# Tokens of a mixture of experts by index, gates through memory, and up weights in two transfers

**Profiler page.** How to read it: one execution, slowest core, us unless ns; L and a number is a source line. 1 busy time by engine, 2 the same in 40 slices (tenths; PEclk the granted TensorE clock), 3 DMA queues, 4 the chain that set the end, 5 groups by cost and what they waited for, 6 DMA issues and landing times.

```text
span 2068.8 us, 31479 instructions
## 1 busy us (share of the span) xinstructions
PE 2011.5 (97%) x13197; PEld 1195.2 (58%) x13197; DVE 970.1 (47%) x1731; ACT 415.5 (20%) x917; POOL 60.9 (3%) x63
## 2 busy tenths in 40 slices
PE   8989999999998999999999999999999999999997
PEld 5675997465754334322333233365689945669973
DVE  2564899736744000000000000147769984847676
ACT  2464100123552000000101001052420002331001
POOL 0021000000110000000000000100000000000000
PEclk9999999999999999999999999999999999999999
DMA  6223976355306999999999999936467642445430
GB/s 243 96 113 124 364 277 233 147 211 194 145 31 275 406 424 414 414 424 412 424 412 424 424 425 422 374 136 260 160 277 285 271 178 79 133 195 202 163 143 31
DMA packets 70614, 536.02 MB, mean 259 GB/s; under 512 B 10113, under 2 KB 10625, under 8 KB 28385
## 3 DMA queue, kind: packets, MB, share of 16 engines
q1 hardware_dynamic: 53824, 474.28, 57.0%
q10 hardware_dynamic: 13968, 50.86, 6.4%
q0 software_dynamic: 2672, 8.78, 1.2%
HBM read 528.25 MB, written 7.75 MB: 259 GB/s over the span
## 4 chain that ended last, share of the span: by engine, by line
PE 79%; DVE 12%; DMA 5%; ACT 2%; issue 1%; POOL 0%; DVEq 0%; SPq 0%; ACTq 0%
PE ps L91 79%; DVE ring L91 7%; DMA ring<-in_moe 4%; DVE transposed L91 2%; ACT ring L91 1%; DVE natural L91 1%; DVE ada_chunks L91 1%; DMA ring<-in_ada 1%; DVE stat L91 1%; DVE z L91 0%; POOL ring L91 0%; ACT natural L91 0%; DVE residual L91 0%; ACT L91 0%; ACT z L91 0%
## 5 line engine op out<-in xcount | busy, mean ns | idle before, releaser
L91 PE MATMUL ps<-ring 128*32 128x512 f32 (+8 forms) x5968 | 875.3, 443 | 20.7 <-DMA ring<-in_moe 9.0
L91 PEld LDWEIGHTS ps<-ring 128*128 128x128 f32 (+4 forms) x5968 | 467.0, 151 | 363.2 <-issue 334.8
L91 PE MATMUL ps<-ring,transposed 128*128 128x384 f32 (+3 forms) x1344 | 461.3, 498 | 2.0 <-DVE transposed L91 1.3
L91 PEld LDWEIGHTS ps<-ring,transposed 128*128 128x128 f32 x1344 | 250.8, 190 | 183.7 <-issue 60.9
L91 PE MATMUL ps<-ring,z 128*32 128x512 f32 (+4 forms) x1718 | 326.7, 580 | 0.3 <-ACT z L91 0.3
L91 DVE TENSOR_TENSOR z<-z,ps 128x256 f32<-128x256 f32 (+4 forms) x80 | 34.6, 433 | 621.9 <-ACT z L91 601.1
L91 DVE TENSOR_TENSOR ring<-ring 128x512 f32<-128x512 f32 (+3 forms) x320 | 275.8, 862 | 17.3 <-ACT ring L91 0.8
L91 PEld LDWEIGHTS ps<-ring,z 128*32 128x32 f32 (+3 forms) x1718 | 110.2, 129 | 194.5 <-issue 191.7
L91 PE MATMUL ps<-natural,ring 128*128 128x128 f32 (+1 forms) x1472 | 174.6, 275 | 0.6 <-DVE natural L91 0.6
L91 PEld LDWEIGHTS ps<-natural,ring 128*128 128x128 f32 x1472 | 169.6, 192 | 1.2 <-DVE natural L91 1.1
L91 ACT COPY z<-ps 128x256 f32<-128x256 f32 (+6 forms) x112 | 47.0, 419 | 506.5 <-PE ps L91 494.6
(11 more groups left out here) (167 smaller groups left out, 1107.2 us busy)
## 6 DMA issues: line engine op xcount, KB each, us to landing
ring<-in_moe SPq DMA_DIRECT2D x87, 2048.0 KB, 20.3
ring<-in_moe SPq DMA_DIRECT2D x90, 1024.0 KB, 18.6
ring<-in_ffn_up SPq DMA_DIRECT2D x66, 1024.0 KB, 7.0
ring<-in_w_in SPq DMA_DIRECT2D x25, 1536.0 KB, 7.4
ring<-in_ffn_down SPq DMA_DIRECT2D x33, 1024.0 KB, 6.8
ring<-in_ada ACTq DMA_DIRECT2D x55, 512.0 KB, 6.1
ada_chunks<-in_ada ACTq DMA_DIRECT2D x38, 512.0 KB, 6.6
ring<-in_w_out SPq DMA_DIRECT2D x12, 1536.0 KB, 7.7
```

The lines of the kernel that those rows point to most:

```text
L91: self.ins = None if self.book.counting else op(*args, **kw)
```

**Old kernel.**

| | us |
|---|---|
| time, median of 3 (lowest, highest) | 2070.57 (2069.88, 2073.33) |
| the profiled execution's own time | 2070.1 |
| its span | 2068.8 |
| TensorE matmul busy | 2011.5 (97%) |
| VectorE busy | 970.1 (47%) |
| ScalarE busy | 415.5 (20%) |
| GpSimd busy | 60.9 (3%) |

**Reference program.**

```python
def moe_swiglu(x, router_w, router_b, w1, w3, w2):
    logits = (x @ router_w + router_b).astype(jnp.float32)
    top_v, top_i = lax.top_k(logits, TOP_K)
    top_p = jax.nn.softmax(top_v, axis=-1)
    gate = jnp.sum(jax.nn.one_hot(top_i, N_EXPERTS, dtype=jnp.float32) * top_p[..., None], axis=-2)
    out = jnp.zeros_like(x)
    for e in range(N_EXPERTS):
        out = out + gate[..., e:e + 1] * swiglu(x, w1[e], w3[e], w2[e])
    return out

def second_block(x, c, ...):
    for l in range(DEPTH):
        mod = (c_act @ ada_w[l] + ada_b[l])[:, None, :]
        sh1, sc1, g1, sh2, sc2, g2 = jnp.split(mod, 6, axis=-1)
        h = rmsnorm(x, norm_mix_g[l]) * (1.0 + sc1) + sh1
        ...
        x = x + g1 * (mix @ w_out[l])
        h = rmsnorm(x, norm_ffn_g[l]) * (1.0 + sc2) + sh2
        f = (jax.nn.silu(h @ ffn_w1[l]) * (h @ ffn_w3[l])) @ ffn_w2[l]
        x = x + g2 * f
    return rmsnorm(x, final_g)
```

**Modification.** Five things change. Each up transfer of 2 MB becomes two of 1 MB, the first with rows 0 to 3 of eight row blocks and the second with the rest, each with a signal of its own; in memory a partition's run is then 4 KB twice instead of 16 KB once. The normed tokens are stored plainly, and not the tokens but their numbers are scattered by row; the rows of an expert are then read by an indirect transfer. The second tile is normed after the expert order instead of ahead of the logits. The gates of layer 0 go through memory as those of layer 1 do. At the end the second tile's sum is closed ahead of the first tile's scaling.

```diff
@@ -2083,7 +2086,8 @@
     ro_sm = stat[:, 48:48 + NT]
     mw = Carve(row_mem)
     rx_row, rx_chosen, rx_first, rx_of, rx_gate = mw(NE, NT), mw(NE, NT), mw(NE, NT), mw(4), mw(2, NT)
-    sent = nc.dram_tensor("tokens_sent", (ROW_AT[LAST] + CAP[LAST], D), F32, kind="Internal").ap()
+    plain = nc.dram_tensor("tokens_plain", (SEQ, D), F32, kind="Internal").ap()
+    holders = nc.dram_tensor("token_of_row", (ROW_AT[LAST] + CAP[LAST], NUMBER_COLS), I32, kind="Internal").ap()
     made = nc.dram_tensor("tokens_made", (ROW_AT[LAST], D), F32, kind="Internal").ap()
 
     def expert_tokens(x, k):
@@ -2140,8 +2144,6 @@
         dve.part("route")
         dve.wait_ge("route.parts")
         dve(V.tensor_copy, rt_parts, ps[:, 4, 0:SEQ]).then_inc("route.parts.kept")
-        dve_natural("ffn1", 1)
-        dve.part("route")
         dve.wait_ge("route.logits")
         for i in range(NT):
             dve(V.scalar_tensor_tensor, out=ro_L[:, i, :], in0=ps[:, 5, NE * i:NE * i + NE], scalar=stat[:, i:i + 1],
@@ -2163,6 +2165,8 @@
         dve(V.tensor_tensor, ro_tmp, ro_one, spread(C("slots")[:, 0:NE], 1, NE), ALU.mult)
         dve(V.tensor_reduce, ro_idx, ro_tmp, AXX, ALU.add)
         dve(V.tensor_scalar, order_i, ro_idx, float(NPIECE), None, ALU.mult).then_inc("route.order")
+        dve_natural("ffn1", 1)
+        dve.part("route")
         dve.wait_ge("route.places")
         dve(V.tensor_tensor, ro_pv, ps[:, 4, 0:2 * NE].rearrange("p (i e) -> p i e", i=NT), ro_sel, ALU.mult)
         dve(V.tensor_scalar, ro_pv, ro_pv, -1.0, None, ALU.add)
@@ -2187,8 +2191,10 @@
             dve(V.tensor_tensor, ro_tmp, ro_one, spread(ro_ex[:, i, :], 1, NE), ALU.mult)
             dve(V.tensor_reduce, ro_gate[:, :, i], ro_tmp, AXX, ALU.add)
         dve.then_inc("route.gates")
+        dve.wait_ge("rows.plain1")
 
     def act_route():
+        act_plain()
         act.part("route")
         act.wait_ge("route.shifted")
         act(S.activation, ro_ex, ro_ex, ACT.Exp).then_inc("route.exp")
@@ -2213,10 +2219,11 @@
             else:
                 sp.until(freed, value)
             src = d["moe"][p if book.counting else order[x] + p]
-            if (n, part) == (0, "up"):
+            if part == "up":
                 by_half = lambda ap: ap[:, at].rearrange("p (h k n) -> p h k n", h=2, k=2)
-                sp.load(by_half(piece(n))[:, :, 0], by_half(src)[:, :, 0], "first", "moe.first")
-                sp.load(by_half(piece(n))[:, :, 1], by_half(src)[:, :, 1], f"{part}{n % RING_PIECES}", f"moe.{part}{n}")
+                for half in range(2):
+                    sp.load(by_half(piece(n))[:, :, half], by_half(src)[:, :, half], f"{('first', 'up')[half]}{n % RING_PIECES}",
+                            f"moe.{('first', 'up')[half]}{n}")
             else:
                 sp.load(piece(n)[:, at], src[:, at], f"{part}{n % RING_PIECES}", f"moe.{part}{n}")
         for n in range(len(PIECES) + 1):
@@ -2259,7 +2266,12 @@
         dve(V.tensor_reduce, rx_of[:, 0:2], by_token(rx_row), AXX, ALU.max)
         dve(V.tensor_reduce, rx_of[:, 2:4], by_token(rx_row), AXX, ALU.add)
         dve(V.tensor_tensor, rx_of[:, 2:4], rx_of[:, 2:4], rx_of[:, 0:2], ALU.subtract)
-        dve(V.tensor_copy, row_i[:, 0:4], rx_of).then_inc("rows.sent")
+        dve(V.tensor_copy, row_i[:, 0:4], rx_of)
+        dve(V.tensor_reduce, rx_first[:, 0, 0:1], C("tri"), AXX, ALU.add, negate=True)
+        for i in range(NT):
+            dve(V.tensor_scalar, number_i[:, i, :], C("ones")[:, 0:NUMBER_COLS], rx_first[:, 0, 0:1], float(P * (i + 1)),
+                ALU.mult, ALU.add)
+        dve.then_inc("rows.sent")
 
     def dve_rows_back():
 
@@ -2286,21 +2298,31 @@
             dve(V.scalar_tensor_tensor, out=h[:, i, :], in0=xn[:, i, :], scalar=rx_gate[:, c, i:i + 1], in1=h[:, i, :],
                 op0=ALU.mult, op1=ALU.add).then_inc(f"rows.added{c}{i}")
 
+    def act_plain():
+
+        act.part("rows")
+        for i in range(NT):
+            act.wait_ge(f"ffn1.natural{i}")
+            act.load(plain[i * P:(i + 1) * P, :], xn[:, i, :], "plain", f"rows.plain{i}")
+
     def pool_send():
 
-        pool.wait_ge("rows.sent", "ffn1.natural0", "ffn1.natural1", "sent.zero")
+        pool.wait_ge("rows.sent", "rows.zero")
         for c in range(2):
             for i in range(NT):
-                pool.move_rows(sent, row_i[:, 2 * c + i:2 * c + i + 1], xn[:, i, :], None, "sent", f"rows.sent{c}{i}")
+                pool.move_rows(holders, row_i[:, 2 * c + i:2 * c + i + 1], number_i[:, i, :], None, "sent", f"rows.sent{c}{i}")
+        pool.wait_ge("rows.sent11")
+        for k, x in enumerate(BY_ROWS):
+            n, at = CAP[x], ROW_AT[x]
+            pool.load(holder_i[0:n, k, :], holders[at:at + n, :], "holders", f"rows.holders{k}")
 
     def pool_rows(x):
-        n, at = CAP[x], ROW_AT[x]
-        k = BY_ROWS.index(x)
+        n, k = CAP[x], BY_ROWS.index(x)
         if k < 2:
-            pool.wait_ge("rows.sent11", *(f"mo.gather{y}1" for y in PICKED))
+            pool.wait_ge(f"rows.holders{len(BY_ROWS) - 1}", "rows.plain1", *(f"mo.gather{y}1" for y in PICKED))
         else:
             pool.wait_ge(f"mo.gather{BY_ROWS[k - 2]}1")
-        pool.load(rows_at(x)[0:n, :], sent[at:at + n, :], f"rows{k % 2}", f"mo.rows{x}")
+        pool.move_rows(rows_at(x)[0:n, :], None, plain, holder_i[0:n, k, 0:1], f"rows{k % 2}", f"mo.rows{x}")
 
     def pool_store(x):
         y, at = mo_y[lane(x)], ROW_AT[x]
@@ -2338,9 +2360,7 @@
 
     def sp_zero_rows():
 
-        for x in BY_ROWS:
-            at = ROW_AT[x]
-            sp.load(sent[at:at + CAP[x], :], d["zeros"][0:CAP[x], :], "sent_zero", "sent.zero" if x == BY_ROWS[-1] else f"sent.zero{x}")
+        sp.load(holders, d["no_token"], "rows_zero", "rows.zero")
         sp.load(made[0:1, :], d["zeros"][0:1, :], "made_zero", "made.zero")
 
     def pe_mo_gather(x):
@@ -2456,11 +2476,8 @@
 
         x, w, jobs = WAVES[g]
         pe.part("mo")
-        if g == 0:
-            pe.wait_ge("moe.first")
-        else:
-            for _, _, _, block, _ in jobs:
-                pe.wait_ge(f"moe.up{PIECES.index((x, block // 2))}")
+        for _, _, _, block, _ in jobs:
+            pe.wait_ge(f"moe.first{PIECES.index((x, block // 2))}")
         if w == 0:
             pe.wait_ge(f"mo.gather.done{x}0")
         pe.wait_ge(f"mo.hid{g - 2}" if g > 1 else "ple1.kept0")
@@ -2472,8 +2489,8 @@
                 if g:
                     pe_mo_turn(g - 1)
                 pe_mo_aux(2 * g)
-                if g == 0:
-                    pe.wait_ge("moe.up0")
+                for _, _, _, block, _ in jobs:
+                    pe.wait_ge(f"moe.up{PIECES.index((x, block // 2))}")
         pe.key = "moe_waves"
         pe.then_inc(f"mo.up{g}")
 
...
@@ -2812,47 +2829,23 @@
             dve(V.tensor_scalar, o, mod[:, at:at + 8], 1.0, None, ALU.add)
             dve(V.tensor_tensor, o, o, s2(name), ALU.mult).then_inc(f"{('mixb', 'ffnb')[e]}{l}.modulation")
 
-    def dve_adapt_gates():
-
-        dve.part("adapt")
-        for g, at in enumerate((16, 40)):
-            dve(V.tensor_copy, ad_rep[:, 8 * g:8 * g + 8, :], spread(mods[:, at:at + 8], 2, P))
-        dve.then_inc("adapt0.rep")
-
-    def pe_adapt():
-
-        pe.part("adapt")
-        pe.wait_ge("adapt0.rep")
-        for q in range(4):
-            pe.wait_ge("ple1.sig4", "ple1.sig5")
-            for e in range(4):
-                mm(ps[:, 4 + q, e * P:(e + 1) * P], ad_rep[:, 4 * q + e, :], C("ident"))
-            pe.then_inc(f"adapt0.spread{q}")
-
-    def act_adapt():
-        act.part("adapt")
-        for q in range(4):
-            act.wait_ge(f"adapt0.spread{q}")
-            act(S.copy, gates_flat[:, 512 * q:512 * q + 512], ps[:, 4 + q, :])
-        act.then_inc("adapt0.gates")
-
-    def sp_adapt_out():
-
-        sp.wait_ge("adapt1.mod")
-        gates = mods[:, 48:96].rearrange("p (g n) -> p g n", g=2)[:, :, 16:24]
+    def sp_adapt_out(l):
+
+        sp.wait_ge(f"adapt{l}.mod")
+        gates = mods[:, 48 * l:48 * l + 48].rearrange("p (g n) -> p g n", g=2)[:, :, 16:24]
         for g in range(2):
-            sp.load(gate_rows[g].rearrange("(c p) -> p c", p=P), gates[:, g], "gate_rows", f"adapt1.rows{g}",
+            sp.load(gate_rows[g].rearrange("(c p) -> p c", p=P), gates[:, g], "gate_rows", f"adapt{l}.rows{g}",
                     allow_slow_non_contiguous=True)
 
-    def sp_adapt_back():
-
-        sp.wait_ge("adapt1.rows0", "adapt1.rows1", "mixb1.h11")
+    def sp_adapt_back(l):
+
+        sp.wait_ge(f"adapt{l}.rows0", f"adapt{l}.rows1", "mixb1.h11" if l else "ple1.mul5")
         for g in range(2):
-            sp.load(gates2[:, g, :], gate_rows[g:g + 1].to_broadcast([P, D]), "gates", f"adapt1.gates{g}")
+            sp.load(gates2[:, g, :], gate_rows[g:g + 1].to_broadcast([P, D]), "gates", f"adapt{l}.gates{g}")
 
     def banks_read(l):
 
-        return ("adapt0.gates",) if l == 0 else tuple(f"mixb1.h{i}{q}" for i in range(NT) for q in range(2))
```

(27 more changed lines are left out.)

**Forecast.** The prediction saw the expert stage bound by nearly always busy TensorE and full DMA engines together. Costs of 14 us against gains of 9.0 us gave near 2076 us, shifted to 2078 us by a lower queue rate; range 2060 to 2115 us.

**Outcome.** Run time went up by 0.55%.

The changed kernel takes 2081.68 us (median of 5 runs, 2081.31 to 2086.82) against 2070.57 us before: a ratio of 1.0055, with a 95% interval of 1.0044 to 1.0066. It is 11.1 us slower. The execution that was profiled is the one of 2086.8 us. It was already 2.9 us late at the last sum ahead of the router, with a mean granted clock of 0.98 in the first 200 us where before had 1.00.

What follows compares the result with a forecast made beforehand.

Steps and rivals of the forecast that it cites:

- the slower bytes: Expert stage: 182 MB of larger transfers in 4 KB runs take 451 us instead of 433 us, 18 us more.
- loads run ahead at the stage's end: End of the expert stage: about 4 us of the 18 us hide where loads are ahead of TensorE, leaving 14 us.
- the earlier landing: Expert stage: an up piece's first 1 MB lands about 2.5 us before the whole, shortening the last such wait as much.
- the lower rate of a queue alone: Expert stage: part of the lower rate of 4 KB packets alone in one queue may add, shifting 2076 to 2078 us.
- The rate of 404 GB/s: Expert stage: the 87 larger transfers, 182 MB, move at 404 GB/s instead of 421, taking 451 us instead of 433 us.
- The strongest way to the other side: Expert stage: 4 KB packets keep 421 GB/s in a long filled queue, giving 2062 us; faster by over 0.2% had 0.30.
- Fewer bytes in the stage: Expert stage: one MB less is written, a gain of 2.5 us.
- The expert order sooner: Expert stage: the expert order is known 0.4 us sooner, a gain.
- The gates through memory: Second block: sixteen small gate products go, taken as half of a 3.81 us group, a gain of 1.9 us.
- The end: Kernel's end: VectorE closes the second tile before scaling the first and is done about 1.7 us earlier.

**Why the prediction was right in its direction and low in its size.**

The prediction said 2078 us, within 2060 to 2115 us, and slower the likeliest; measured were 2081.7 us against 2070.6 us before.

**The main cause.** The up weights of the experts move in runs of 4 KB instead of 16 KB, and the DMA engines, full in that stage before and after, need more time for the same bytes. The split alone, put in the kernel before, costs 16.9 us. With the two transfers kept and only their runs lengthened to 8 KB by another layout, the changed kernel falls from 2081.68 to 2071.88 us. With one transfer and runs of 8 KB it takes 2073.26 us, and with one transfer and runs of 16 KB, which leaves the four other changes alone, 2068.23 us.

A time per MB and a time per packet describe all four layouts. In 600 us of the expert stage (9600 us of engine time) the kernel before needed 98.8% for 247.79 MB in 22,691 packets, the changed one 100.0% for 241.71 MB in 52,859. Solved for the two unknowns, that gives 11.3 ns for each packet. By the same two numbers two transfers of 8 KB runs should need 99.2% and one such transfer 99.1%; they needed 99.3% and 99.2%, where without a time per packet 97.9% would have done. The 87 larger transfers have 128 x 3 packets more each, 33,408 in all. At 11.3 ns on 16 engines these are an estimated 23.6 us. The measured cost, 13.5 to 16.9 us, is less. The queue's share had 1.2% to rise in those 600 us, 7.2 us of all engines, and half a piece now lands earlier. Either can take up the rest, which no run separated.

**How TensorE pays.** Against the kernel with the four other changes alone, the changed kernel's expert stage is 15.9 us longer in the profiles. Of these, 8.5 us are longer waits for weights (18.1 against 9.6 us), and 7.0 us are TensorE busy for longer with the same products (693.0 against 686.0 us). Behind waits of 3.4 and 3.3 us a group of matmuls took 6.3 and 6.5 us that otherwise took 3.6 us, and the mean granted clock was 0.83 in the 20 us around each, where the other kernel had 1.00. The prediction counted the waits only and had no term for the clock behind them.

**The cost of the split: the net was near, its terms were not.** The prediction took 18 us for the slower bytes, let 4 us hide where loads run ahead at the stage's end, took 2.5 us off for the earlier landing, and put about 2 us on top for the lower rate of a queue alone: 13.5 us, which is what the split costs on top of the other changes (13.5 to 14.4 us), and less than the 16.9 us it costs alone. That is partly luck. The 18 us were too small against the 23.6 us estimated above. The 4 us at the end did not hide: TensorE's longest wait for weights, 3.53 us at 1331 us, falls there, where before it waited for none after 1180 us. The rate of 404 GB/s had been forecast for the up weights; the queue as a whole, down weights with it, moved at 404 in 1164 to 1264 us, so the up weights must have been slower. The strongest way to the other side, that small packets keep the full rate in a long filled queue, did not come about.

The Trainium skill's page "DMA: Bandwidth & Descriptors", section "Why small descriptors are slow (HBM only)", gives a fixed overhead of about 3 cycles per packet. As an estimate with that page's fabric clock of 850 MHz this is 3.5 ns, or 7 us for the 33,408 packets. The direction agrees; the measured 11.3 ns decides on the size.

**The earlier landing of half a piece.** Forecast were 2.5 us. Two transfers with two signals against one, at equal runs of 8 KB, give an expert stage of 704.1 instead of 706.2 us and waits for weights of 9.8 instead of 12.3 us in the traces; the times, 2071.88 and 2073.26 us, lie within each other's intervals. It is about right and not settled.

**Fewer bytes in the stage.** Storing tokens plainly and scattering their numbers was to give 2.5 us. With the four other changes alone the expert stage is 700.8 us instead of 703.9 us. The size agrees, but not the way: TensorE's waits for weights did not shrink (9.6 us against 9.0 us), and the 3 us are TensorE busy for less time (686.0 against 688.9 us), at a mean granted clock of 1.00 against 0.99. That fewer bytes brought this is not shown, so the agreement may be luck.

**The expert order sooner.** Forecast were 0.4 us. From the last sum ahead of the router to the first load it took 10.71 us before and 10.51 us with the four other changes alone. In the changed kernel's profile it took 11.34 us, with a granted clock of 0.57 between 639 and 643 us. The same fall, to 0.57 and 0.60, is in the profiles of the kernels with runs of 8 KB, one transfer or two (11.34 and 11.35 us). It is not in that of the four changes alone, which differs from the one with a single transfer of 8 KB runs only in the layout of weights that are loaded later. Why it comes and goes is open.

**The gates through memory cost time, where 1.9 us of gain were forecast.** This is the largest miss. The prediction took the sixteen small products as half of a group of 3.81 us on the path. They are the whole group, and they stood in a place where TensorE otherwise waits for VectorE. Without them it idles 3.16 us, so the next group starts only 0.9 us sooner (5.11 us after the start of the one ahead of the gap, instead of 6.00 us). It then runs at 1.2 GHz and takes 8.2 us instead of 5.3 us. Put back, the sixteen products make the kernel with the four changes 2.5 us faster (2065.69 against 2068.23 us) and this stretch 2.1 us shorter in the trace, with the pause gone and the granted clock at 1.00. By the times this is a miss of 4.4 us. The Trainium skill's page "TensorE: Matmul & The Clock Gate", section "Part 1: The HAM clock gate (the "warmup" mystery)", states that an idle TensorE falls to 1.2 GHz and a busy one returns to 2.4; the trace agrees, with 0.86, 0.50 and 0.75 in the three stretches after the pause began.

**The end.** VectorE's new order was to give 1.7 us; from the last matmul to the end of the span it gives 1.4 us (10.96 to 9.60): nearly right.

**The sum.** The other four changes together gave 3.3 us where 6.5 were forecast. These 3.2 us are nearly all of the 3.6 us by which the time was forecast too low, and the gates' miss of 4.4 us is more than that.

**What stays open.** The split costs 16.9 us alone and 13.5 to 14.4 us on top of the others. With the interval of the first, 14.3 to 21.1 us, the two are not clearly different. The traces show TensorE waiting 23.8 us for weights in the one and 18.1 us in the other; no run separated which of the four changes softens it.

**What to carry to other kernels.**

Where a stage keeps the DMA engines full, count packets as well as bytes: each cost 11.3 ns of an engine here. So a transfer is best split where its runs stay long, and the layout in memory and in SBUF has to follow the split. Before a small operation is taken off a busy engine, look at what the engine would do in its place; if it would wait, the operation was free, and the pause can take the clock with it. The same holds for a wait for data: here 8.5 us of longer waits came with 7.0 us of slower matmuls.

**What was not expected of the hardware.**

- Two transfers of 1 MB to 64 partitions each, instead of one of 2 MB to all 128, brought the DMA rate of the expert stage (1000 to 1100 us) from 418 to 233 GB/s, with the engines' share still at 99%, and the kernel to 2622 us. The Trainium skill's page "SBUF — State Buffer", section "Door 1: The DMA port swizzle (why `[64,N]` ≈ `[32,N]`)", says that partitions 0 to 63 reach only 8 of the 16 ports. The trace comes near half the rate, though transfers to both halves stood in the queue at once (17 were issued in those 100 us, and each landed 46.0 us after its issue in the median).
- SyncE's issue of a load took 333 ns in the median before and 1751 ns in the changed kernel (longest 6.6 us). With two transfers of 8 KB runs it was 333 ns again, and with one of 8 KB runs 383 ns (longest 4.5 us), so the number of transfers alone does not make it long. As the DMA engines stood at 100.0% meanwhile, the longer issue isn't shown to cost anything by itself:

```profile
L116 SPq DMA_DIRECT2D ring<-in_moe x264: 345/1751/6563, 646.2 to 1328.2; - x132
```

- 4 KB packets in a queue that had just started moved at 333 GB/s of engine time. In the filled queue they cost far less: a run of 16 KB takes 623 ns at 421 GB/s on 16 engines, and three packets more add 34 ns to it, 5.4%.
